# Memory normalised during the output projection, its key tiles spread over two seams, and zeros multiplied before the first product

## The chip, the cores and the metric

The kernel runs on one core of a Trainium2 chip. The metric is the device time of one launch in microseconds; three runs are shown, and their median stands for the kernel. One further execution was profiled, and every row below comes from it. Its clock starts at the beginning of its span.

## What is computed

One token block of 512 positions (x, 512 x 1024) goes through three layers, beside a memory of 256 positions (m, 256 x 1024). Cut to what matters here:

```
hn  = rms_norm(x, mix_pre);   mix = hybrid_mixer(hn)        # mLSTM and GLA, both directions
x   = x + rms_norm(y @ w_out, mix_post)                     # y: the gated heads
x   = x + rms_norm(conv_ffn(rms_norm(x, ffn_pre)), ffn_post)
x   = x + pool_conv_mixer(rms_norm(x, mix2_0))              # 31 taps of convolution, window means
k, v = split(rms_norm(m, mem0) @ wkv)                       # memory: 1024 -> 2 x 1024
x   = x + cross_attention(rms_norm(x, xa0), k, v)           # 4 heads of 256
x   = x + conv_ffn_2(rms_norm(x, ffn2_0))
...                                                         # then MLA, a second memory attention, conv_ffn_2, a last norm
```

All is float32. Every large product is made of three matmuls on rounded halves (a = aH + aL): aH bH + aH bL + aL bH.

## The kernel before, in words

**Layout.** Activations stand transposed, channels on the 128 partitions, in 8 chunks of 128 x 512: XT is x, hnH and hnL the halves of its normalised form, actH and actL the halves of the value to be projected, MIX a result, memT, memH, memL the same for the memory (8 chunks of 128 x 256). The row factor of a norm (rstd) is multiplied in after the product, except in the two places called posts (post0 behind w_out, post1 behind the first feed-forward), where the new x has to be known first.

**Weights.** They come in 343 units, in the order of the table SEQ, through a ring of four places (RING = 4). For each unit SP issues the DMA into raw (line 546) as soon as the place is free; POOL splits it with two instructions, wH (line 631) and wL (line 634), once TensorE has finished the unit four places earlier (split_unit waits for unit_done). For units named in MEMORY ScalarE makes wH (memory_high, line 1590) and POOL only wL. A unit of 1024 columns normally feeds one output tile: 8 chunks x 3 matmuls = 24 matmuls, made by project (lines 744 to 746). Its first `lead` tiles are made together, chunk by chunk, so that each input chunk is used by several tiles as it arrives; for the first feed-forward ff0_gu0 lead is 3. One tile needs one PSUM bank; claim waits until the bank's last user has been evacuated.

**The order of work.** Every engine's program is written out by hand in program order; TILES gives the order of PSUM tiles on TensorE and OWN_BANKS their banks. On POOL the loop over runs of equal units is broken at unit ff0_gu0 number 4 (RING): there odd_low (line 674) makes the low half of the odd input chunks of ff0_gu0, four instructions, and signals hn_ready in chunk order with VectorE, which makes the even ones (low, line 2254).

**The lead-in.** lead_in makes the 48-column gate product (3 matmuls for each chunk), key_query(i, k) chunk k of tile i of a_qk. After the eighth chunk first_sums (lines 804, 811) makes the row sums of squares.

**Seam 0 (post0).** After w_out, TensorE sums the squares of its output (post_sums, lines 1160 and 1162), ScalarE makes the root (post_norm; Ln and Exp behind a table load, lines 1863 to 1867), VectorE the new x chunk by chunk (lines 2432, 2434), ScalarE hnH, VectorE or POOL hnL, and feed_forward(0) begins.

**The memory.** It is loaded after post0; squares, root and norm run beside the first third of feed_forward(0) (memory_norm, the sum of squares as TensorE's tile mem_sums), the halves beside the second third (memory_input, memory_low). Its key tiles (memory_key: 24 matmuls of 256 columns) are made in this order: number 0 ahead of post_sums("post1"), 1 to 3 behind it, 4 to 7 behind pc_in. Then come the value tiles (memory_values(0, 0), (0, 1), each 4 units over 2 banks, 12 matmuls of 512 columns a unit), with pool_group(0) (line 1256) in the second of them; later conv_mean (line 1269).

**Beside pc_in and the memory's tiles** VectorE runs the 31-tap convolution (tap, line 2744, 120 instructions) with window sums and means between its taps. ScalarE at step 6 of its loop waits for the first 62 taps (conv31), then copies two convolution banks (line 1968), fills two window banks (line 1934) and only at step 7 evacuates the first two value tiles (memory_values, line 1919).

```
                if i == 6:
                    act.wait_ge(sig("conv31"), 2 * CONV_K)
```

Of the kernel before, what the change touches and what calls it, by code (L numbers as in the profile page):

```python
# [101 lines left out]
for _n, _c, _w in UNITS:  # L102
# [22 lines left out]
MEMORY += [POS["mem_k0", _i] for _i in range(8)]  # L125
# [9 lines left out]
             "w_out": [0, 1, 2, 5, 6, 7, 0, 1]}  # L135
# [18 lines left out]
TILES += [("w_out", (0, 1, 2)), ("norm_b", (2, 3)), ("w_out", range(3, 8)), ("post0", 1)]  # L154
for _i in range(3):
    if _i == 1:
        TILES += [("mem_k0a", (0,)), ("post1", 1), ("mem_k0a", (1,)), ("pc_in", (4, 8, 5)), ("row_sum3", 1),
                  ("pc_in", (9,)), ("conv", (0, 1)), ("pc_in", (6, 10, 7, 11, 0, 1, 2, 3)), ("conv", (2, 3)),
                  ("mem_k0b", 4), ("mem_v0", 4), ("mem_k1", 8), ("pool", (0, 1)), ("mem_v1", (0, 1)),
# [3 lines left out]
                          "pc_in": [3, 6, 7, 0, 0, 2, 7, 1, 1, 6, 0, 2], "mem_k0a": [4, 5], "mem_k0b": [1, 2, 3, 1],  # L163
# [30 lines left out]
    for _t, _c in enumerate(THIRDS):  # L194
        TILES += [(f"ff{_i}_gu{_t}", 2 * _c)]
        if (_i, _t) == (0, 0):
            TILES += [("ff0_d0", range(4)), ("mem_sums", 1), ("ff0_d0", range(4, 8))]
        else:
            TILES += [(f"ff{_i}_d{_t}", 8 if (_i, _t) != (2, 2) else WHOLE)]
# [12 lines left out]
for _n, _i in [(_n, _i) for _n, _c in TILES for _i in _c]:  # L212
# [13 lines left out]
    elif _n in ("mem_k0a", "mem_k0b"):  # L226
        TILE_DONE[_t] = ("unit", POS["mem_k0", 2 * _i + 1 if _n == "mem_k0a" else 4 + _i] + 1)
# [10 lines left out]
NORMS = ["mix_pre", "ffn_pre", "mem0", "mix2_0", "mem1", "xa0", "ffn2_0", "mix2_1", "xa1", "ffn2_1"]  # L238

SQ_END, _at = {}, 0  # L240
for _n in ("mix_pre", "ffn_pre", "mem", "mix2_0"):
# [26 lines left out]
def key_tile(i):  # L268

    return TILE0["mem_k0a"] + i // 2 if i < 4 else TILE0["mem_k0b"] + i - 4  # L270


def program(nc, x_t, mem_t, positions, weights, pool_w, gla_w2, vecs, consts, masks, out):
    ctx = ExitStack()
    with ctx:
# [113 lines left out]
        rmem = at("rmem", [P, MEM], offset=up2)  # L389
        sinT = at("sinT", [P, NB, 32], offset=up2 + 1088)  # L390
# [101 lines left out]
        def conv_out_tile(c_):  # L492

            return TILE0[("ln_mean", "ln_var")[c_]] if c_ < 2 else TILE0["conv"] + c_

# [239 lines left out]
        def _(pe):  # L735
# [78 lines left out]
            def memory_key(i):  # L814
# [5 lines left out]
                if i > 3 or i % 2 == 0:  # L820
                    claim(n)
                to = psum(n)[:, MEM:2 * MEM] if i in (1, 3) else psum(n)[:, 0:MEM]
# [47 lines left out]
            def feed_forward(f, norm):  # L870
                for t, chunks in enumerate(THIRDS):
# [5 lines left out]
                    if (f, t) == (2, 2):  # L877
# [3 lines left out]
                            after={3: lambda: row_sums(TILE0["mem_sums"], "mem", MEM)} if (f, t) == (0, 0) else {},  # L881
# [67 lines left out]

# [2256 lines left out]
```

## Time and profile before

| what | us |
|---|---|
| median of three runs | 2017.86 |
| lowest, highest | 2017.0, 2018.45 |
| the profiled execution: its own time | 2019.5 |
| its span, first to last instruction | 2017.7 |
| TensorE matmuls busy | 1993.6 (99%) |
| POOL busy | 1448.2 (72%) |
| VectorE busy | 954.0 (47%) |
| ScalarE busy | 616.6 (31%) |
| mean granted TensorE clock | 0.997 |

In the rows, PE is TensorE's matmuls, PEld its weight loads, DVE VectorE, ACT ScalarE. A timeline row gives start, duration, engine, line, operation, output and inputs with their sizes; the bracket at its end is the idle time before it and what ended it. Matmuls are pipelined, so what a matmul costs in a stream is the distance between starts, not its duration.

### The profile page before, as it was taken

The numbers are of one execution on the slowest core, as the hardware profiler recorded it, in microseconds if no ns is written. First come the engines' busy times: TensorE is split into PE (matmuls) and PEld (weight loads), VectorE is DVE, ScalarE is ACT, GpSimd is POOL, SyncE is SP. The second block draws the span as 40 slices with busy tenths as digits, with TensorE's granted clock in tenths as the row PEclk, the third lists the DMA queues.
The fourth block names the chain that finished last, engine by engine and source line by source line (L and its number), as shares of the span: only waits on it lengthen the run. The fifth ranks groups of instructions, "written<-read, shape, count | busy, mean of one in ns | idle before, by whom it ended". The sixth has DMA issues, their size and how long they took to land.

```text
span 2017.7 us, 25748 instructions
## 1 busy us (share of the span) xinstructions
PE 1993.6 (99%) x9490; PEld 1629.8 (81%) x9490; DVE 954.0 (47%) x1578; ACT 616.6 (31%) x1172; POOL 1448.2 (72%) x736
## 2 busy tenths in 40 slices
PE   8999989999999999999999999999999999999998
PEld 6787778888888888788888888877678888888887
DVE  4566544233433898465431332363655653223134
ACT  5454442221013434433210110235743321111012
POOL 7623379777777877874977778687569388787774
PEclk9999999999999999999999999999999999999999
DMA  4741233332323345321333323233013123232322
GB/s 164 145 66 63 74 110 105 95 103 94 95 90 108 105 146 168 105 84 42 115 94 95 103 85 105 74 104 113 11 32 105 53 87 104 94 102 94 101 85 66
DMA packets 58298, 190.79 MB, mean 95 GB/s; under 512 B 6416, under 2 KB 10256, under 8 KB 58096
## 3 DMA queue, kind: packets, MB, share of 16 engines
q1 hardware_dynamic: 54720, 184.42, 30.1%
q10 hardware_dynamic: 3472, 4.88, 0.8%
q8 instruction: 76, 1.25, 0.3%
q14 instruction: 30, 0.25, 0.0%
HBM read 183.50 MB, written 2.10 MB: 92 GB/s over the span
## 4 chain that ended last, share of the span: by engine, by line
PE 98%; DVE 1%; ACT 1%; DMA 0%; POOL 0%; issue 0%; SPq 0%; DVEq 0%; ACTq 0%
PE bank L744 30%; PE bank L746 30%; PE bank L745 30%; PE bank L1465 2%; PE bank L1122 1%; PE bank L1479 1%; PE bank L1495 1%; PE bank L1033 1%; PE bank L804 0%; PE bank L1195 0%; PE bank L1144 0%; DMA raw<-weights 0%; PE bank L977 0%; PE bank L1364 0%; PE bank L1139 0%; PE bank L1278 0%
## 5 line engine op out<-in xcount | busy, mean ns | idle before, releaser
L631 POOL TENSOR_TENSOR wH<-raw,zero 128x1024 fp32r<-128x1024 f32 (+1 forms) x303 | 579.5, 1913 | 389.0 <-PE bank L746 371.8
L634 POOL TENSOR_TENSOR wL<-raw,wH 128x1024 fp32r<-128x1024 f32 (+1 forms) x303 | 719.5, 2375 | 23.8
L744 PE MATMUL bank<-hnH,wH 128*128 128x512 f32 (+1 forms) x1456 | 575.6, 395 | 13.8 <-POOL wL L625 7.4
L745 PE MATMUL bank<-hnL,wH 128*128 128x512 f32 (+1 forms) x1456 | 569.2, 391 | 0.0
L746 PE MATMUL bank<-hnH,wL 128*128 128x512 f32 (+1 forms) x1456 | 569.1, 391 | 0.0
L744 PEld LDWEIGHTS bank<-hnH,wH 128*128 128x128 f32 (+1 forms) x1456 | 274.0, 188 | 77.9 <-DVE hnL L2254 15.5
L746 PEld LDWEIGHTS bank<-hnH,wL 128*128 128x128 f32 (+1 forms) x1456 | 274.0, 188 | 58.8 <-issue 0.9
L745 PEld LDWEIGHTS bank<-hnL,wH 128*128 128x128 f32 (+1 forms) x1456 | 274.2, 188 | 58.5 <-issue 2.1
L744 PE MATMUL bank<-actH,wH 128*128 128x512 f32 (+1 forms) x802 | 309.8, 386 | 0.0
L746 PE MATMUL bank<-actH,wL 128*128 128x512 f32 (+1 forms) x802 | 308.3, 384 | 0.0
L745 PE MATMUL bank<-actL,wH 128*128 128x512 f32 (+1 forms) x770 | 295.7, 384 | 0.0
L2359 DVE TENSOR_TENSOR bank<-bank,rstd 128x512 f32<-128x512 f32 x66 | 46.1, 699 | 283.1 <-PE bank L746 283.1
L744 PEld LDWEIGHTS bank<-actH,wH 128*128 128x128 f32 x802 | 150.7, 188 | 30.1 <-issue 0.5
L746 PEld LDWEIGHTS bank<-actH,wL 128*128 128x128 f32 x802 | 150.7, 188 | 30.0
L745 PEld LDWEIGHTS bank<-actL,wH 128*128 128x128 f32 x770 | 144.7, 188 | 28.9 <-issue 0.2
L1609 ACT ACTIVATE bank<-gpad,VT 128x512 f32<-128x512 f32 x66 | 51.7, 783 | 345.1 <-DVE gpad L2357 345.1
L1612 ACT ACTIVATE cva<-bank 128x512 f32<-128x512 f32 x66 | 39.5, 598 | 369.1 <-DVE bank L2283 369.1
L701 POOL TENSOR_TENSOR wL<-raw,wH 128x1024 fp32r<-128x1024 f32 x32 | 76.6, 2405 | 30.2 <-ACT wH L1590 30.0
L2386 DVE TENSOR_TENSOR XT<-bank,XT 128x512 f32<-128x512 f32 x32 | 22.1, 692 | 135.3 <-PE bank L746 135.3
L2744 DVE SCALAR_TENSOR_TENSOR bank<-glp,VT,bank 128x512 f32<-128x512 f32 x120 | 82.2, 760 | 0.1
L1560 ACT ACTIVATE hnH<-XT,VT 128x512 fp32r<-128x512 f32 x48 | 34.6, 721 | 130.9 <-DVE XT L2823 106.4
L2357 DVE TENSOR_TENSOR gpad<-bank,rstd 128x512 f32<-128x512 f32 x66 | 45.6, 692 | 56.9 <-PE bank L746 56.8
(415 smaller groups left out, 2575.1 us busy)
## 6 DMA issues: line engine op xcount, KB each, us to landing
raw<-weights SPq DMA_DIRECT2D x315, 512.0 KB, 3.5
raw<-weights SPq DMA_DIRECT2D x28, 384.0 KB, 3.0
XT<-x_t SPq DMA_DIRECT2D x8, 256.0 KB, 6.2
XT<-x_t ACTq DMA_DIRECT2D x1, 2048.0 KB, 8.3
maxB<-rowM SPq DMA_DIRECT2D x7, 256.0 KB, 14.6
out<-MIX SPq DMA_DIRECT2D x13, 128.0 KB, 1.8
qkO<-qkA SPq DMA_DIRECT2D x4, 256.0 KB, 4.1
memT<-mem_t ACTq DMA_DIRECT2D x1, 1024.0 KB, 5.4
```

The costliest lines, as they stand in the source:

```text
L631: nc.gpsimd.tensor_tensor(wH[:, slot, 0:w], raw[:, slot, 0:w], nothing.broadcast_to([P, w]), ALU.add)\
L634: nc.gpsimd.tensor_tensor(wL[:, slot, 0:w], raw[:, slot, 0:w], wH[:, slot, 0:w].bitcast(F32), ALU.subtract).then_inc(split, 1)
L701: nc.gpsimd.tensor_tensor(wL[:, slot, 0:w], raw[:, slot, 0:w], wH[:, slot, 0:w].bitcast(F32), ALU.subtract).then_inc(split, 1)
L744: mm(out_, aH, bH, start=first, stop=False)
L745: mm(out_, aH, bL, start=False, stop=False)
L746: return mm(out_, aL, bH, start=False, stop=last)
L1465: last = mm(psum(n)[:, c0 * P:c0 * P + w], QC[0:96, h, b * P:b * P + P], KC[0:96, h, 0:w], start=True, stop=True)
L1609: run(psum(n)[:, :], gpad[:, s_, mid:mid + S], ACT.Identity, bias=v(f"fconv_b{f}", q), scale=v(f"fconv_w{f}", 3 * q + 1)).then_inc(sig("co ...
L1612: free(run(cva[:, s_, :], psum(n)[:, :], ACT.Gelu_apprx_tanh if f == 0 else ACT.Silu), n)
L2357: tt(gpad[:, s_, 2:2 + S], psum(n)[:, :], rstd[:, :], ALU.mult).then_inc(sig("gate_in"), 1)
L2359: tt(psum(n + 1)[:, :], psum(n + 1)[:, :], rstd[:, :], ALU.mult)
L2744: ins = stt(psum(n)[:, :], glp[:, c_, k:k + S], w, psum(n)[:, :], ALU.mult, ALU.add)
```

## The change

1. **Lead-in.** keep_busy multiplies zeros: four matmuls of 16 x 512 before the first real one, as soon as zero is set, and one after chunk 1. key_query(0, k) now trails lead_in by three chunks instead of two, and key_query(1, 0 to 2) comes after it.
2. **Memory early.** ScalarE issues the load of memT just before it loads x back, ahead of w_out. It squares memT into two PSUM banks, VectorE adds the squares into rmem; TensorE's mem_sums (one 256-column product) comes after the fourth w_out tile. memory_halves (ScalarE) and memory_norm (VectorE) then make root, norm and halves between the third and the fourth evacuation of w_out. The steps for this inside feed_forward(0) go, and so does the table load in post0.
3. **Key tiles.** 0 and 1 are made behind post_sums("post0"), 2 ahead of post_sums("post1"), 3 to 5 behind it, 6 and 7 behind pc_in. Units of tiles 0 and 1 now lie between w_out and ff0_gu0 in SEQ. MEMORY holds key units 2 to 5 only: of the others POOL makes both halves. Tiles 0 and 1 are kept in KTA and copied to KT later.
4. **Banks.** w_out, post0, mem_sums, key tiles and ff0_d0 have new banks.

```diff
@@ SEQ
-        SEQ += [("mem_k0", _i) for _i in range(4)]
+        SEQ += [("mem_k0", _i) for _i in range(2, 6)]
...
-        SEQ += [("mem_k0", _i) for _i in range(4, 8)]
+        SEQ += [("mem_k0", _i) for _i in (6, 7)]
...
+    elif _n == "w_out":
+        SEQ += [(_n, _i) for _i in range(_c)] + [("mem_k0", _i) for _i in range(2)]
...
-MEMORY += [POS["mem_k0", _i] for _i in range(8)]
+MEMORY += [POS["mem_k0", _i] for _i in range(2, 6)]
@@ TensorE, lead-in
+            def keep_busy(times, n):
+                for _ in range(times):
+                    mm(psum(n)[0:16, :], zero[:, 0:16], zero[:, 0:1].broadcast_to([P, S]), start=True, stop=True)
+            pe.wait_ge(sig("zero_set"), 1)
+            keep_busy(4, TILE0["cum"])
             for k in range(KD):
                 wait_hn("mix_pre", k)
                 lead_in(k)
-                if k >= 2:
-                    key_query(0, k - 2)
-                if k >= 5:
-                    key_query(1, k - 5)
-            key_query(0, 6)
-            key_query(0, 7)
+                if k == 1:
+                    keep_busy(1, TILE0["cum"])
+                if k >= 3:
+                    key_query(0, k - 3)
+            for k in range(KD - 3, KD):
+                key_query(0, k)
+            for k in range(3):
+                key_query(1, k)
             first_sums()
@@ TensorE, seams
-            project("w_out", actH, actL, ready=mixed_ready, lead=3)
+            project("w_out", actH, actL, ready=mixed_ready, lead=3, after={3: memory_sums})
...
             post_sums("post0")
+            memory_key(0)
+            memory_key(1)
             feed_forward(0, "ffn_pre")
-            memory_key(0)
+            memory_key(2)
             post_sums("post1")
-            for i in (1, 2, 3):
+            for i in (3, 4, 5):
                 memory_key(i)
...
-            for i in range(4, 8):
+            for i in (6, 7):
                 memory_key(i)
@@ ScalarE
+            act.dma_start(memT[:, :, :], mem_t.rearrange("(k p) m -> p k m", p=P)).then_inc(sig("mem_raw"), 16)
             act.dma_start(XT[:, :, :], x_t.rearrange("(k p) s -> p k s", p=P)).then_inc(sig("x_back"), 16)
...
+            for c_ in range(KD):
+                if c_ < 2:
+                    gone_wait(act, TILE0["norm_b"] + 2 + c_)
+                else:
+                    act.wait_ge(sig("mem_added"), c_ - 1)
+                run(memory_bank(c_), memT[:, c_, :], ACT.Square).then_inc(sig("mem_sq"), 1)
...
-                nc.scalar.preload_act_table_set("natural_log_exp_and_others")
+                if post == "post1":
+                    nc.scalar.preload_act_table_set("natural_log_exp_and_others")
...
             for m in range(KD):
+                if m == 3:
+                    memory_halves()
@@ VectorE
+            memory_squares()
             dve.wait_ge(sig("x_back"), 16)
             for m in range(KD):
+                if m == 3:
+                    memory_norm()
                 post_squares("w_out", m)
```

TensorE at the lead-in. Before, behind the first three chunks of the gate product (48 columns) the tiles of a_qk (128 columns) begin:

```order
L744 MATMUL bank<-hnH,wH 48x512
L745 MATMUL bank<-hnL,wH 48x512
L746 MATMUL bank<-hnH,wL 48x512
L744 MATMUL bank<-hnH,wH 128x512
L745 MATMUL bank<-hnL,wH 128x512
```

Now:

```order
L957 MATMUL bank<-zero 16x512 x4
L750 MATMUL bank<-hnH,wH 48x512
L751 MATMUL bank<-hnL,wH 48x512
L752 MATMUL bank<-hnH,wL 48x512
...
L957 MATMUL bank<-zero 16x512
L750 MATMUL bank<-hnH,wH 48x512
```

Five products of zeros are new; the real ones are the same in number.

POOL at seam 0. Before, a unit of 1024 columns is a pair of rows, and the last of the four units ff0_gu0 0 to 3 is followed by the four low halves of odd_low:

```order
L631 TENSOR_TENSOR wH<-raw,zero 128x1024
L633 REGISTER_ALU
L634 TENSOR_TENSOR wL<-raw,wH 128x1024
L718 REGISTER_ALU
L718 COMPARE_AND_BRANCH
L674 TENSOR_TENSOR hnL<-MIX,hnH 128x512 x4
```

Now, from key unit 0 on (the key units are the two pairs ahead of the branch; the pairs left out are ff0_gu0 1 and 2):

```order
L637 TENSOR_TENSOR wH<-raw,zero 128x1024
L640 TENSOR_TENSOR wL<-raw,wH 128x1024
L637 TENSOR_TENSOR wH<-raw,zero 128x1024
L640 TENSOR_TENSOR wL<-raw,wH 128x1024
L724 UNCONDITIONAL_BRANCH
L637 TENSOR_TENSOR wH<-raw,zero 128x1024
L640 TENSOR_TENSOR wL<-raw,wH 128x1024
...
L724 REGISTER_ALU
L724 COMPARE_AND_BRANCH
L680 TENSOR_TENSOR hnL<-MIX,hnH 128x512 x4
```

The two key units stand ahead of the four ff0_gu0 units, and the odd low halves stand behind all of them.

TensorE at seam 0. Before, the products of ff0_gu0 follow the two sums:

```order
L1160 MATMUL bank<-ssq,CT 128x512
L1162 MATMUL bank<-sq,CT 128x512
L744 MATMUL bank<-hnH,wH 128x512
L745 MATMUL bank<-hnL,wH 128x512
L746 MATMUL bank<-hnH,wL 128x512
```

Now 48 products of 256 columns (two key tiles) stand between:

```order
L1179 MATMUL bank<-ssq,CT 128x512
L1181 MATMUL bank<-sq,CT 128x512
L750 MATMUL bank<-memH_140,wH 128x256
L751 MATMUL bank<-memL_142,wH 128x256
L752 MATMUL bank<-memH_140,wL 128x256
```

The same 48 have left the place behind pc_in, ahead of the value tiles.

## Rows read from the trace of the kernel before

**Rows 1.** The page, part 1: busy us, share of the span, instructions.
```profile
PE 1993.6 (99%) x9490; PEld 1629.8 (81%) x9490; DVE 954.0 (47%) x1578; ACT 616.6 (31%) x1172; POOL 1448.2 (72%) x736
```

**Rows 2.** Whom TensorE waited for: total us, times, longest.
```profile
PE bank L744 <- POOL wL L625: 7.4, 1, 7.4
PE bank L744 <- DVE hnL L2254: 6.0, 2, 5.6
```

**Rows 3.** Timeline of the lead-in, PE.
```profile
10.61 0.66 PE L744 MATMUL bank<-hnH,wH 128*48 128x512 f32 x1 [0.47 <-DVE hnL L2254]
...
12.37 0.79 PE L744 MATMUL bank<-hnH,wH 128*128 128x512 f32 x1 [0.24 <-POOL wL L634]
...
15.95 0.49 PE L746 MATMUL bank<-hnH,wL 128*128 128x512 f32 x1
...
25.22 1.02 PE L804 MATMUL bank<-ssq,CT 128*128 128x512 f32 x2
26.08 0.39 PE L811 MATMUL bank<-CT,ssq 128*128 128x1 f32 x3
```

**Rows 4.** Timeline of the lead-in, the other engines.
```profile
0.75 0.11 POOL L608 MEMSET zero<- 128x16 f32 x1 [0.29 <-POOLq L3199]
...
10.94 0.75 DVE L2254 SCALAR_TENSOR_TENSOR hnL<-bank,VT,hnH 128x512 fp32r<-128x512 f32 x1 [0.38 <-ACT bank L1641]
...
21.27 0.69 DVE L2455 TENSOR_TENSOR ssq<-bank,sq 128x512 f32<-128x512 f32 x1
```

**Rows 5.** Timeline of seam 0, PE.
```profile
283.31 0.79 PE L744 MATMUL bank<-hnH,wH 128*128 128x512 f32 x1 [5.57 <-DVE hnL L2254]
...
307.95 0.59 PE L804 MATMUL bank<-ssq,CT 128*128 128x512 f32 x1
```

**Rows 6.** Seam 0 by stretches: us, busy by engine, PEclk, DMA share, GB/s.
```profile
286.00:288.00 2.00, 2.00 (x6) 1.58 (x5) 1.86 (x4) 1.79 (x4) 0.00 (x0) 0.50 0.00 0
...
290.00:292.00 2.00, 2.00 (x10) 1.65 (x9) 1.86 (x3) 1.66 (x3) 0.21 (x1) 1.00 0.00 0
```

**Rows 7.** Timeline of w_out and seam 0, POOL.
```profile
247.55 1.89 POOL L631 TENSOR_TENSOR wH<-raw,zero 128x1024 fp32r<-128x1024 f32 x1 [23.29 <-PE bank L746]
...
277.78 1.89 POOL L631 TENSOR_TENSOR wH<-raw,zero 128x1024 fp32r<-128x1024 f32 x1
...
284.52 1.28 POOL L674 TENSOR_TENSOR hnL<-MIX,hnH 128x512 fp32r<-128x512 f32 x1 [2.43 <-ACT XT L1878]
288.16 1.29 POOL L674 TENSOR_TENSOR hnL<-MIX,hnH 128x512 fp32r<-128x512 f32 x1 [2.35 <-ACT XT L1878]
```

**Rows 8.** Timeline of w_out and seam 0, ACT and DVE.
```profile
265.09 0.60 ACT L1857 ACTIVATE MIX<-bank 128x512 f32<-128x512 f32 x1 [4.35 <-PE bank L746]
...
270.53 0.60 ACT L1857 ACTIVATE MIX<-bank 128x512 f32<-128x512 f32 x1 [4.35 <-PE bank L746]
...
282.51 0.74 DVE L2254 SCALAR_TENSOR_TENSOR hnL<-bank,VT,hnH 128x512 fp32r<-128x512 f32 x1
```

**Rows 9.** Timeline of the first key tile, PE.
```profile
646.60 0.28 PE L744 MATMUL bank<-memH,wH 128*128 128x256 f32 x1
...
649.47 1.02 PE L1160 MATMUL bank<-ssq,CT 128*128 128x512 f32 x2
```

**Rows 10.** Timeline of the value tiles, PE, ACT and DVE.
```profile
749.86 0.40 PE L744 MATMUL bank<-wH,memH 128*128 128x512 f32 x1
...
756.70 1.02 PE L1256 MATMUL bank<-pooled,pwt 128*128 128x512 f32 x2
...
748.99 0.60 ACT L1919 ACTIVATE VM<-bank 128x512 f32<-128x512 f32 x1
...
740.95 5.36 DVE L2744 SCALAR_TENSOR_TENSOR bank<-glp,VT,bank 128x512 f32<-128x512 f32 x8
```

**Rows 11.** The end of the first window mean, DVE, and the stage by stretches.
```profile
756.12 0.17 DVE L2732 TENSOR_TENSOR pooled<-bank,upad 128x16 f32<-128x16 f32 x1
...
720.00:760.00 40.00, 40.00 (x221) 34.69 (x220) 40.00 (x65) 18.73 (x25) 32.94 (x15) 1.00 0.56 173
```

More of the change, by code:

```diff
@@ L195 @@
         TILES += [(f"ff{_i}_gu{_t}", 2 * _c)]
[L196 to L199, printed above, removed]
+        TILES += [(f"ff{_i}_d{_t}", 8 if (_i, _t) != (2, 2) else WHOLE)]
 TILES += [("end0", 3), ("end1", (0,)), ("row_sum_end", (0,)), ("end1", (1, 2)), ("row_sum_end", (1,))]
@@ L1152, in mixed_ready, with memory_sums @@
                 gone_wait(pe, TILE0["y_turn"] + k if k < 4 else TILE0["norm_b"] + k - 4)
-            project("w_out", actH, actL, ready=mixed_ready, lead=3)
+            def memory_sums():
+                n = TILE0["mem_sums"]
+                pe.wait_ge(sig("mem_added"), KD)
+                claim(n)
+                mm(psum(n)[:, 0:MEM], ones, rmem[:, :], start=True, stop=True).then_inc(tile_done, 1)
+            project("w_out", actH, actL, ready=mixed_ready, lead=3, after={3: memory_sums})
             def post_sums(post):
@@ L1617, in feed_forward @@
                     if t == 0 and f == 0:
[L1618 to L1620 removed]
+                        act.wait_ge(mem_in, 32)
                         for m in range(KD):
@@ L1880, in post_norm @@
                         new_square(c_ - 1)
+                if first == 0:
+                    tile_wait(act, key_tile(0))
+                    free(run(KTA[:, :, :], psum(key_tile(0))[:, :].rearrange("p (t m) -> p t m", t=2), ACT.Copy),
+                         key_tile(0))
                 for c_ in range(0 if first == 0 else KD - 1, KD):
@@ L1884, in post_norm, with memory_halves @@
                     new_square(c_)
+            def memory_halves():
+                n = TILE0["mem_sums"]
+                tile_wait(act, n)
+                link(run(psum(n)[:, 0:MEM], psum(n)[:, 0:MEM], ACT.Ln, bias=v("eps"), scale=1.0 / D))
+                run(psum(n)[:, 0:MEM], psum(n)[:, 0:MEM], ACT.Exp, scale=-0.5).then_inc(sig("mem_root"), 1)
+                for c_ in range(KD):
+                    act.wait_ge(sig("mem_normed"), c_ + 1)
+                    high(memH[0][:, c_, :], memory_bank(c_), v("mem0", c_))
+                    run(memT[:, c_, :], memory_bank(c_), ACT.Copy).then_inc(sig("mem_kept"), 1)
             for m in range(KD):
+                if m == 3:
+                    memory_halves()
                 n = TILE0["w_out"] + m
@@ L1939, in window_copy @@
                 run(win[g % 2][:, PADU:], window_bank(g)[:, :], ACT.Copy).then_inc(sig("window_copied"), 1)
-            for i in (0, 2):
+            for i in (2, 4):
                 memory_key(0, i)
+            run(KT[0][:, 0:2, :], KTA[:, :, :], ACT.Copy)
             for c_ in range(4):
@@ L1949, in _ @@
                     memory_input(1)
-            for i in range(4, 8):
-                memory_high(GATES + i)
             for i in range(28):
-                if i < 4:
+                if i in (2, 3):
                     memory_key(0, 4 + i)
```

76 lines of the change are left out of this document (44 added, 32 removed).

## The prediction

> **What bounds the kernel now.** I read the page first: TensorE's matmuls are busy for 99% of the span, all other engines for far less [rows 1]. So time changes only by what TensorE does or waits for, and by its clock. The list of whom TensorE waited for comes next: two waits stand out, 7.4 us for the first split weights, and 6.0 us for hnL, of which one is 5.6 us long [rows 2]. The timeline places them. The first is the start. The second is seam 0: the first product of feed_forward(0) starts at 283.31, after 5.57 us of idle [rows 5]. Behind each gap the clock is low. In the lead-in a product lasts 0.66 us at 10.61 and 0.79 at 12.37, but 0.49 at 15.95, across the rise [rows 3]. At seam 0 the granted clock is 0.50 at 286 to 288 us and 1.00 from 290 on, the levels of 1.2 and 2.4 GHz [rows 6]. What that costs: from 283.31 to the row sums at 307.95 stand 96 matmuls (four tiles). One tile of 24 takes 5.44 us at full clock (two evacuations, 265.09 and 270.53 [rows 8]), so 0.227 us a matmul; 96 need 21.8 us and took 24.6, so **2.9 us** went to the clock. The seam as a whole costs 8.5 us. That is the prize. The question is what stands behind the gap once two key tiles fill it, and what becomes of the place they leave.
>
> **The lead-in.** Before the sums at 25.22 there are 57 real matmuls (24 gate, 24 and 9 for two tiles), and 9 of them are done when the tenth starts at 12.37, released by the split of unit 1 [rows 3]. In the change 48 remain when chunk 3 of hnL is there, at 10.94 + 0.75 = 11.7 [rows 4]; the first three need no unit 1, and the order of the rest lets none wait: chunk 7 is needed at about 17.2. At full clock 48 x 0.227 = 10.9, so the sums start at 22.6 and not at 25.2: **-2.6 us**. The squares they add are ready at 21.27 + 0.69 = 21.96 [rows 4], still in time, though only by 0.7: more than that could not be gained here. The zeros themselves: one float32 product of 512 columns takes 26.08 - 25.22 = 0.86 us at full clock [rows 3], twice that at half; four from 0.9 on (zero is set at 0.86 [rows 4]) end between 4.3 and 7.8. The first real product could start at 7.4 [rows 2], so they cost 0 to 0.4 us there, and the wait of 0.47 us before 10.61 [rows 3] takes that up. The fifth lies in the same wait. Lower bound of the gain: if zeros on 16 columns do not raise the clock, it rises where it did, and the fifth zero (1.7 us at half clock) pushes three matmuls behind 12.4: 0.7 us slower. I take -2.6, since nothing but the clock and the input chunks stands against it. Behind the sums ScalarE's root and VectorE's work start from TensorE's sums, so they move along.
>
> **Seam 0, TensorE.** A key tile takes 649.47 - 646.60 = 2.87 us [rows 9], so two 5.7. Before, TensorE's two sums ended at 283.31 - 5.57 = 277.7 [rows 5]. The mem_sums product moved in costs 0.4 (half an 0.86), so the key tiles run from 278.1 to 283.9 in the clock of before. The first hnL, ready at 282.51 + 0.74 = 283.25 [rows 8], comes no later: its root waited for a table load, which goes. On TensorE's side the gap is closed.
>
> **Seam 0, POOL.** This is what decides. POOL had fallen behind in w_out: from 247.55 to 277.78 it starts seven splits more, one each 4.32 us, and at 277.78 it splits ff0_gu0 unit 3, the fourth [rows 7]. Two key units are now put ahead of those four, without ScalarE's help, since they are not in MEMORY. So at 277.78 POOL begins unit 1; unit 2 ends at 286.4, unit 3 at 290.7, and only then comes odd_low. The third of the tiles made together needs unit 2: TensorE makes chunk 0 of two tiles at 283.9 to 285.3 and of the third at 286.4 to 287.1. Then it needs the low half of chunk 1, from POOL: before it started at 284.52 [rows 7], now at 290.8, ready at 292.1. A new gap of 4.9 us. From there 63 matmuls at 0.227 follow (seven chunks, three tiles), 14.3 us; the chain of later chunks (3.64 us for two, from POOL's starts at 284.52 and 288.16 [rows 7]; TensorE takes 4.1) keeps ahead. The lead of ff0_gu0 ends at 306.4. Before it ended at 307.95 - 5.44 = 302.5. So **+3.9 us**, with 5.7 us of key tiles done in it, and with no fall of the clock yet counted. Bounds: if POOL were never late, the key tiles end at 283.9 and 72 matmuls at full clock at 300.2: -2.3. The upper bound is with the clock's fall, below.
>
> **Memory beside w_out.** The load of 1 MB issued at 231 and 16 short steps of squares and sums are done by about 250, mem_sums is wanted after the fourth tile at 254. Then 16 steps on ScalarE and 16 on VectorE, some 10 us, delay the evacuation of tiles 3 to 5 to about 269; tile 7 ends at 275.8 and no bank is wanted meanwhile. Cost 0. If they took over 20 us, root and hnL of chunk 0 would be late, but POOL's 4.9 us cover the first of that. In feed_forward(0) mem_sums goes: **-0.4**. The halves that leave it were hidden.
>
> **Seam 1.** One key tile ahead of the sums and three behind, as before; all four are units that ScalarE helps with, as before. 0.
>
> **The place they leave.** Behind pc_in two key tiles are missing, so TensorE is 5.7 us earlier against VectorE, which is busy for 40.00 of 40 us there [rows 11]. TensorE's second value group at its second block (749.86) needs a bank that ScalarE frees at 748.99 + 0.60 [rows 10]: 0.3 us of slack. ScalarE is at that evacuation only after its wait for the 62nd tap, which VectorE ends at 740.95 + 5.36 = 746.3 [rows 10], and four copies. Free of a weight copy it could be 0.7 earlier, at 748.9. TensorE arrives at 749.86 - 5.74 = 744.1 and waits 4.8 to 5.4 us. Then 6.84 us of products lead to pool_group(0), whose input is ready at 756.12 + 0.17 [rows 11]: 756.4 instead of 756.70. So of the 5.7 us only **-0.3** comes home; the chain through VectorE is what bounds this stage, and seam 0's filling was paid for by nothing.
>
> **The clock in the new gaps.** Two idles of about 4.9 us are new, where one of 5.57 us had the clock fall at a price of 2.9. What either costs lies between 0 (no fall) and 2.9 (as that row). I take 1.4 for the two together: each as likely to fall as not, and at half the row's price, since the gaps are shorter. **+1.4.**
>
> **Sum:** -2.6 + 3.9 - 0.4 - 0.3 + 1.4 = +2.0 us. Against the profiled execution (span 2017.7, its own time 2019.5) that is 2021.5; that execution lies 1.6 above the median of 2017.86, to which the same change gives **2019.9**. A measurement of this kernel tells 0.2%, 4 us, from no change: I forecast no change.
>
> On the clock the rows show a rise 8.8 us after the first product of the lead-in (7.4 to 16.2 [rows 2, 3]) and one less than 7 us after that of seam 0 [rows 5, 6]. The Trainium skill, TensorE: Matmul & The Clock Gate, Part 1, says that the monitor of activity runs freely and is not started by the kernel, so that the point of change moves between launches; the two unequal delays agree. By that rule my +1.4 is 0 in one launch and up to 5.8 in another, and the sum 2018.5 or 2024.3; it is the ground of the slower rival.
>
> **Rivals.**
> - **POOL is not late, the seam is closed** (20%). For it: it needs only that a low half gets ahead or that splits are faster there. Against: seven starts at even 4.32 us, and the order of the rows. Then -2.6 - 2.3 - 0.4 - 0.3 = -5.6: 2012.3. If also the value tiles did not wait, 4.8 more.
> - **The zeros do not raise the clock** (14%). For it: they fill 16 of 128 columns. Against: TensorE is busy with them all the same. Then +0.7 in place of -2.6: 2023.2 with the clock term, 2021.8 without.
> - **The clock falls in both new gaps at full price** (12%), the rival on the other side. +0.6 + 5.8: 2024.3, slower. It decides from 3.4 us on, both falls together, or one with the zeros failing.
> - **The memory is not ready** (4%): TensorE stands behind mem_sums in w_out for each us that load and squares end behind 254. 3 us of this: 2022.9.
> - My forecast, 50%: between 2016.5 and 2021.9.
>
> **Range and chances.** 2012.5 to 2023.5 takes in most of the first two rivals and leaves out the last of the slow ones and the first rival's lower half. The forecast's own range is 2016.5 to 2021.9. Faster by over 0.2% (below 2013.8): the first rival, 0.19. Slower by over 0.2% (above 2021.9): both falls, half of the zeros' case, a late memory, 0.20. Within: 0.61.
>
> **What would show it.** In the profile of the changed kernel: the row sums of the lead-in at 22.6, with distances of 0.23 before 12 us. ff0_gu0's second chunk waiting about 5 us for POOL's hnL, behind two idle-free key tiles. TensorE waiting about 5 us for ScalarE's evacuation of VM in the second value group, or for pooled. The granted clock at 0.50 behind one or both. I am wrong if the wait on POOL's hnL is under 2 us, if the value tiles run through, or if the sums come at 25.

## The result and the profile after

| | before | changed |
|---|---|---|
| median, 8 runs each | 2018.03 us | 2024.18 us |
| lowest, highest | 2016.61, 2018.45 | 2023.62, 2025.15 |
| profiled execution, its span | 2019.5, 2017.7 | 2024.61, 2022.8 |

The ratio is 1.0031, with an interval of 1.0022 to 1.0040: slower by 6.15 us. The forecast was 2019.9, its range 2012.5 to 2023.5, and no change by its own limit of 0.2%. It was wrong by 4.3 us, the range missed the value by 0.7, and the change is clear of that limit: 0.31% slower.

The page of the changed kernel, part 1 (as [rows 1]), shows hardly anything. TensorE has ten matmuls more, the five products of zeros, each recorded as two. It is busy for 4.6 us more; the rows of the zeros alone last 6.0.

```profile
PE 1998.2 (99%) x9500; PEld 1630.1 (81%) x9500; DVE 938.9 (46%) x1579; ACT 611.5 (30%) x1173; POOL 1455.9 (72%) x740
```

Whom TensorE waited for (as [rows 2]; total us, times, longest) names both new gaps:

```profile
PE bank L750 <- ACT VM L1959: 5.2, 2, 4.7
PE bank L750 <- POOL hnL L680: 4.5, 1, 4.5
PE bank L750 <- POOL wL L631: 2.0, 1, 2.0
PE bank L750 <- POOL wL L640: 1.2, 1, 1.2
```

The timeline of PE gives the stages. Of the changed kernel: the zeros, the first real product, the row sums of the lead-in, post_sums, the two waits of seam 0, the row sums of feed_forward(0), the third row sums, the value tiles, pool_group(0), conv_mean.

```profile
0.91 4.95 PE L957 MATMUL bank<-zero 128*16 128x512 f32 x8 [0.91 <-POOL zero L614]
7.91 0.40 PE L750 MATMUL bank<-hnH,wH 128*48 128x512 f32 x1 [2.04 <-POOL wL L631]
23.05 1.02 PE L810 MATMUL bank<-ssq,CT 128*128 128x512 f32 x2
...
274.02 1.02 PE L1179 MATMUL bank<-ssq,CT 128*128 128x512 f32 x2
284.38 0.50 PE L750 MATMUL bank<-hnH,wH 128*128 128x512 f32 x1 [1.24 <-POOL wL L640]
289.87 0.79 PE L750 MATMUL bank<-hnH,wH 128*128 128x512 f32 x1 [4.52 <-POOL hnL L680]
311.56 1.02 PE L810 MATMUL bank<-ssq,CT 128*128 128x512 f32 x2
...
684.74 1.02 PE L810 MATMUL bank<-ssq,CT 128*128 128x512 f32 x2
752.58 0.79 PE L750 MATMUL bank<-wH,memH 128*128 128x512 f32 x1 [4.73 <-ACT VM L1959]
762.04 1.02 PE L1277 MATMUL bank<-pooled,pwt 128*128 128x512 f32 x2
809.15 1.02 PE L1291 MATMUL bank<-ssq,CT 128*128 128x512 f32 x2
```

The marks of before that are not among the rows ahead: post_sums, the third row sums, conv_mean.

```profile
275.77 0.59 PE L1160 MATMUL bank<-ssq,CT 128*128 128x512 f32 x1
...
681.60 1.02 PE L804 MATMUL bank<-ssq,CT 128*128 128x512 f32 x2
804.02 1.02 PE L1270 MATMUL bank<-ssq,CT 128*128 128x512 f32 x2
```

From these rows, [rows 3], [rows 5] and [rows 11], the way from mark to mark:

| stage | before | changed | difference |
|---|---|---|---|
| start to the lead-in's sums | 25.22 | 23.05 | -2.17 |
| to post_sums | 250.55 | 250.97 | +0.42 (mem_sums moved in) |
| to the row sums of feed_forward(0) | 32.18 | 37.54 | **+5.36** |
| to the third row sums | 373.65 | 373.18 | -0.47 (mem_sums moved out) |
| to pool_group(0) | 75.10 | 77.30 | +2.20 |
| to conv_mean | 47.32 | 47.11 | -0.21 |

The sum is +5.13, and the spans differ by 5.1: nothing happens elsewhere. The two places are seam 0 and the value tiles.

The clock (stretches in us, the column before the last two is the granted clock) was low behind both gaps:

```profile
290.00:292.00 2.00, 2.00 (x5) 1.61 (x6) 1.86 (x3) 0.00 (x0) 1.18 (x1) 0.50 0.65 240
292.00:294.00 2.00, 2.00 (x6) 1.55 (x6) 1.96 (x4) 1.50 (x3) 0.10 (x1) 0.55 0.03 8
294.00:296.00 2.00, 2.00 (x10) 1.61 (x10) 1.86 (x4) 1.51 (x4) 0.44 (x1) 1.00 0.00 0
...
754.00:756.00 2.00, 2.00 (x6) 1.58 (x5) 2.00 (x4) 0.40 (x1) 1.96 (x1) 0.50 0.00 0
756.00:758.00 2.00, 2.00 (x6) 1.51 (x6) 2.00 (x4) 1.14 (x2) 1.68 (x2) 0.50 0.22 31
758.00:760.00 2.00, 2.00 (x11) 1.62 (x9) 2.00 (x6) 0.43 (x1) 1.13 (x1) 1.00 0.60 231
```

TensorE worked from 289.87 to 293.8 and from 752.58 to 758.0 at 1.2 GHz, half of 2.4. Half of 3.9 and 5.4 us is lost on TensorE: 1.95 and 2.7, **4.65 us** where I had put 1.4. So the first suspect was the clock. The experiments show that it is not so simple.

POOL and VectorE in seam 0 of the changed kernel: the fourth ff0_gu0 split, odd_low, and VectorE behind it.

```profile
286.25 2.34 POOL L640 TENSOR_TENSOR wL<-raw,wH 128x1024 fp32r<-128x1024 f32 x1
288.55 1.26 POOL L680 TENSOR_TENSOR hnL<-MIX,hnH 128x512 fp32r<-128x512 f32 x1
...
289.90 0.75 DVE L2293 SCALAR_TENSOR_TENSOR hnL<-bank,VT,hnH 128x512 fp32r<-128x512 f32 x1 [5.99 <-POOL hnL L680]
```

VectorE stood there for 5.99 us, because hn_ready is counted in chunk order: it may not give chunk 2 before POOL gave chunk 1. With it stood every later new x, and its square. My prediction had only looked at TensorE behind POOL.

### The profile page after: what moved, and what is told of

Same layout as the page of the kernel before. It is cut to its first block, busy times and chain, and to the rows that moved or that the text cites. A ratio compares the mean times of both kernels' runs of the same rounds, so it can differ in the third digit from the quotient of the medians.

```text
span 2022.8 us, 25714 instructions
## 1 busy us (share of the span) xinstructions
PE 1998.2 (99%) x9500; PEld 1630.1 (81%) x9500; DVE 938.9 (46%) x1579; ACT 611.5 (30%) x1173; POOL 1455.9 (72%) x740
## 4 chain that ended last, share of the span: by engine, by line
PE 93%; DVE 3%; POOL 1%; issue 1%; ACT 1%; DMA 0%; SPq 0%; POOLq 0%; DVEq 0%; ACTq 0%
PE bank L750 28%; PE bank L752 28%; PE bank L751 28%; DVE bank L2803 2%; PE bank L1486 2%; PE bank L1134 1%; POOL wH L637 1%; PE bank L1500 1%; PE bank L1516 1%; PE bank L1045 1%; POOL wL L640 0%; DVE memL L2293 0%; PE bank L1216 0%; PE bank L1156 0%; PE bank L810 0%
## 5 line engine op out<-in xcount | busy, mean ns | idle before, releaser
L637 POOL TENSOR_TENSOR wH<-raw,zero 128x1024 fp32r<-128x1024 f32 (+1 forms) x307 | 586.7, 1911 | 386.4 <-PE bank L752 369.5
L640 POOL TENSOR_TENSOR wL<-raw,wH 128x1024 fp32r<-128x1024 f32 (+1 forms) x307 | 730.0, 2378 | 24.1
L707 POOL TENSOR_TENSOR wL<-raw,wH 128x1024 fp32r<-128x1024 f32 x28 | 67.1, 2402 | 32.2 <-ACT wH L1611 31.9
```

The source lines that it names most:

```text
L637: nc.gpsimd.tensor_tensor(wH[:, slot, 0:w], raw[:, slot, 0:w], nothing.broadcast_to([P, w]), ALU.add)\
L640: nc.gpsimd.tensor_tensor(wL[:, slot, 0:w], raw[:, slot, 0:w], wH[:, slot, 0:w].bitcast(F32), ALU.subtract).then_inc(split, 1)
L707: nc.gpsimd.tensor_tensor(wL[:, slot, 0:w], raw[:, slot, 0:w], wH[:, slot, 0:w].bitcast(F32), ALU.subtract).then_inc(split, 1)
```

## The experiments

Each is compared with the kernel before on the same chip; its medians there were 2018.16 to 2018.24. The intervals reach about 2 us to either side of a median. "Seam" is the way from post_sums to the row sums of feed_forward(0), less 5.44 us where a fifth tile stands in it (before 32.18, changed 37.54). "Value stage" is the way from the third row sums to conv_mean (before 122.42, changed 124.41).

| run | median | ratio to before, interval | seam | value stage |
|---|---|---|---|---|
| e1 lead-in alone, in before | 2016.51 | 0.9994 (0.9984 to 1.0004) | 30.94 | 122.36 |
| e2 its order alone | 2016.94 | 0.9994 (0.9984 to 1.0003) | 31.22 | 122.37 |
| e3 zeros in seam 0, in before | 2017.77 | 1.0001 (0.9991 to 1.0011) | 31.60 | 122.36 |
| e4 zeros in both gaps, in the change | 2022.74 | 1.0022 (1.0013 to 1.0032) | 37.25 | 122.89 |
| e5 low halves on VectorE | 2024.21 | 1.0029 (1.0018 to 1.0041) | 34.91 | 124.51 |
| e6 values evacuated first | 2024.99 | 1.0034 (1.0022 to 1.0047) | 36.97 | 125.30 |
| e7 e5 and e6 | 2024.04 | 1.0030 (1.0019 to 1.0042) | 34.92 | 125.37 |
| e8 key tiles in the old places | 2015.74 | 0.9986 (0.9977 to 0.9996) | 31.52 | 122.39 |
| e9 e5, row sums a tile later | 2017.97 | 0.9998 (0.9989 to 1.0008) | 30.87 | 123.42 |
| e10 as e6, pool_group(0) one unit later | 2024.31 | 1.0028 (1.0017 to 1.0038) | 38.52 | 123.71 |
| e11 e9 and e10 | 2017.35 | 0.9994 (0.9984 to 1.0004) | 30.88 | 122.87 |
| e12 e8, zeros, sums later | **2014.59** | 0.9979 (0.9970 to 0.9989) | 29.38 | 122.39 |
| e13 e4, sums later | 2021.16 | 1.0015 (1.0006 to 1.0025) | 35.68 | 122.87 |
| e14 e3, sums later | 2016.42 | 0.9992 (0.9983 to 1.0002) | 29.95 | 122.35 |
| e15 e12 without its zeros | 2016.30 | 0.9988 (0.9978 to 0.9997) | 31.15 | 122.40 |

### e1 and e2: the lead-in

e1 puts the new lead-in, zeros and order, into the kernel before; e2 the order alone.

```diff
...
+            pe.wait_ge(sig("zero_set"), 1)
+            keep_busy(4, TILE0["cum"])
             for k in range(KD):
                 wait_hn("mix_pre", k)
                 lead_in(k)
...
+                if k == 1:
+                    keep_busy(1, TILE0["cum"])
+                if k >= 3:
+                    key_query(0, k - 3)
...
```

> The kernel before with the lead-in of the change alone: five zero products and the new order. If the trace of the changed kernel reads right, the row sums of squares start at 23.05 instead of 25.22 and the whole kernel gains the same 2.2 us, about 2015.8. Rival: the gain is eaten by a later wait, and the time stays at 2018.

> The same with the five products of zeros left out, the new order kept. If the zeros raise the clock, the clock rises here only at about 16 us as before and the gain is gone: row sums at 25 to 26 us, 2018 to 2018.5. Rival: the order was what helped, and the sums still come at about 23 us.

Measured: the lead-in alone gains 1.7 us of medians, its order alone 1.2; neither interval excludes no change. The sums stood at 22.89 and 23.57, so e2 came as its rival had it. In e1 the clock had risen by 4.3 us, in e2 only by 12.4. So zeros do raise it, and the rival that said they do not is out. But by the medians the order gives most of the gain; the 0.4 us between e1 and e2 are within their spread.

The size came out smaller than the profile of before promised, and e3, whose lead-in is that of before, tells why. Its timeline:

```profile
12.29 0.50 PE L744 MATMUL bank<-hnH,wH 128*128 128x512 f32 x1 [0.82 <-POOL wL L634]
...
23.96 0.59 PE L804 MATMUL bank<-ssq,CT 128*128 128x512 f32 x1
```

The tenth real product lasted 0.79 us in the profile of before [rows 3] and 0.50 here: the clock had risen before it. The same code has its sums at 25.22, 23.96 and (in e14) 24.34. Seam 0 likewise: e1 has it as before has, with the same 5.57 us of idle, and takes 30.94 instead of 32.18, because the low clock lay earlier:

```profile
282.00:284.00 2.00, 2.00 (x6) 1.62 (x5) 1.96 (x4) 1.30 (x4) 1.28 (x1) 0.50 0.30 119
284.00:286.00 2.00, 2.00 (x10) 1.55 (x10) 1.86 (x3) 1.66 (x3) 0.21 (x1) 0.96 0.00 0
```

There TensorE started again at 280.94 and was at full clock from 284.2; in before it started at 283.31 and was so from 289.2. The point of change moves between executions, so the price of the low clock at this gap was half of 3.3 us here, 1.6, and 2.9 there. By this the profiled execution of before was a dear one.

### e3 and e4: no fall of the clock

e3 multiplies six zeros in seam 0 of before; e4 five in each of the two gaps of the change (its edit is shown; that of e3 has `(6, 0)[k]` and another free bank).

```diff
+            def held(f, norm, k):
+                if f == 0 and k < 2:
+                    if k == 0:
+                        gone_wait(pe, TILE0["w_out"] + 5)
+                    keep_busy((0, 5)[k], TILE0["w_out"] + 5)
+                wait_hn(norm, k)
...
+                        if i == 0 and b == 1 and u0 == POS["mem_v0", 4]:
+                            gone_wait(pe, TILE0["pc_in"] + 3)
+                            keep_busy(5, TILE0["pc_in"] + 3)
```

> The kernel before with six products of zeros (5.2 us) in the 5.57 us gap of seam 0 and nothing else; their results are used by nothing. If the slow products behind the gap come from idleness alone, the granted clock stays at 1.00, row sums of feed_forward(0) come 2.9 us earlier (305.1 instead of 307.95) and the kernel takes about 2015.1. Rival: the zeros on 16 columns do not hold the clock, or they delay the first real product: no gain, 2018 or up to 0.5 us more.

> The changed kernel with five products of zeros in each of its two new gaps: ahead of the wait for chunk 1 in seam 0, and ahead of the wait for ScalarE's evacuation in the value tiles; their results are used by nothing. In the changed kernel's trace the clock is at half for 3.9 us and 5.4 us behind these gaps, 1.95 and 2.7 us lost. If that is the part of the loss that I under-priced, the time falls by 4.6 us, from 2024.2 to 2019.6, and both waits stay. Rival: the loss is the waits themselves or another contention, and the time stays within 1 us of 2024.2.

In e4 the clock stayed at 1.00 from 3.9 us until TensorE's work was done, as wished. Yet only 1.44 us came back, not 4.65, though the executions of the two do not overlap (2022.40 to 2023.08, and 2023.62 to 2025.15). Seam 0 took 37.25 us instead of 37.54. The timeline shows what stood there, and the view by tile what it was:

```profile
310.96 1.13 PE L813 MATMUL bank<-ssq,CT 128*128 128x512 f32 x2 [1.44 <-DVE ssq L2296]
```

```profile
L2296 DVE TENSOR_TENSOR ssq<-ssq,MIX x7: 691/694/2762, 300.6 to 308.6; 128x512 f32<-128x512 f32 x7
```

In before (first line) the same seven additions (minimum, median, maximum in ns, first and last start) were even. In the changed kernel (second line) only the last was long, and done at 305.4 + 2.3 = 307.7; its row sums came at 311.56. TensorE did not wait for them in either:

```profile
L2247 DVE TENSOR_TENSOR ssq<-ssq,MIX x7: 691/692/694, 297.0 to 301.4; 128x512 f32<-128x512 f32 x7
L2286 DVE TENSOR_TENSOR ssq<-ssq,MIX x7: 691/693/2267, 301.0 to 305.4; 128x512 f32<-128x512 f32 x7
```

An addition takes 0.69 us, but up to 2.76 while POOL splits. POOL, of e4:

```profile
302.90 2.36 POOL L637 TENSOR_TENSOR wH<-raw,zero 128x1024 fp32r<-128x1024 f32 x1 [2.77 <-PE bank L752]
305.34 2.72 POOL L640 TENSOR_TENSOR wL<-raw,wH 128x1024 fp32r<-128x1024 f32 x1
```

POOL begins when TensorE has finished a unit: at 302.90 here, at 305.10 in the changed kernel, at 301.49 in before, whose last addition started at 301.4. So a TensorE that keeps its clock releases POOL earlier, POOL runs into the additions, and the row sums wait. The seven additions together took 5.04 us in e10, where POOL begins only behind them, and 5.05 in before; 6.62 in the changed kernel, 10.27 in e4 and 12.29 in e5, the earlier POOL began against them. No run holds POOL back, so this cause is read from the rows alone. e3 missed its 2.9 us in the same way: additions of 10.27 us, 1.48 us of waiting for ssq, 0.6 us of seam won, and a median of 2017.77 for 2018.17, which is no change by its interval. The Trainium skill, SBUF — State Buffer, "SBUF: two separate sides", says that VectorE and GpSimd share one port pair as an exclusive lock, held for a whole instruction, and that a VectorE operation with two SBUF inputs competes for it with a GpSimd operation that reads SBUF. By that rule an addition of 0.69 takes up to one more POOL instruction of 1.9 to 2.4 us. The 2.76 agrees, and POOL's own first half takes 2.36 where it took 1.89 alone [rows 7].

### e5 and e6: the two waits taken away, and e7, both

e5 lets VectorE make all low halves of post0; e6 lets ScalarE evacuate the value tiles first and puts pool_group(0) behind the lead of mem_k1.

```diff
@@ e5
...
-                    for c_ in range(1, KD, 2):
-                        odd_low(c_)
...
-                    if post == "post0" and c_ % 2:
-                        nhn[0] += 1
-                        return
@@ e6
                 if i == 6:
+                    memory_values(0, 0)
                     act.wait_ge(sig("conv31"), 2 * CONV_K)
...
-            memory_values(0, 1, after={2: lambda: pool_group(0)})
+            memory_values(0, 1)
...
-                    after={1: lambda: pool_group(1), 5: lambda: pool_group(2)})
+                    after={1: lambda: pool_group(0), 3: lambda: pool_group(1), 5: lambda: pool_group(2)})
```

> The change, but VectorE makes all eight low halves of post0; POOL's four (odd_low) go, and ScalarE's copies for them. In the profile of the changed kernel VectorE itself stood 5.99 us at 289.90, waiting for POOL's first low half, and with it every later new x. Theory (POOL behind its four splits costs the seam, and the clock and the late row sums follow from it): the 4.5 us wait for POOL's hnL goes, what stays is about 1.2 us for the third unit's split; 66 matmuls at 0.227 from 284.4 and one tile of 5.44 put the row sums at about 304.9 instead of 311.6, no fall of the clock in seam 0, 6 to 7 us less in all: 2017.5 to 2018.5. Rival (the new x, not POOL, bounds the seam; VectorE with 2.2 us a chunk is then slower than POOL and VectorE together): a chain of VectorE waits of some tenths each in the lead, and row sums that wait for ssq: no more than 3 us less, 2021 or above.

> The change, but ScalarE evacuates the first two value tiles ahead of its wait for 62 taps, and the window sums' product pool_group 0 comes after the lead of mem_k1 instead of inside the second value group (pool_group 1 two tiles later). In the profile of the changed kernel conv_mean is 124.4 us behind the third row sums (684.74 to 809.15), in that of before 122.4, and VectorE is done with its taps and sums 118.1 us behind them in before (681.60 to 799.73). Theory (the place the keys left is bound by ScalarE's order and by pool_group's input, not by the amount of VectorE's work): the 4.7 us wait for VM goes, with it the fall of the clock there (2.7), and conv_mean comes at 118 to 119 us behind the row sums: 5.5 to 6.3 us less, 2018 to 2018.7. Rival (VectorE's 40 of 40 us is the bound, as the prediction said: only the clock comes back): pool_group or conv_mean wait for VectorE, 2.0 to 2.7 us less, 2021.5 to 2022.2.

> Both edits (VectorE makes all low halves of post0; value tiles evacuated first, pool_group later). If the two costs are independent, their gains add: 2024.2 - 6.5 - 6 = 2011.7, range 2011 to 2013, faster than before by 0.3%, and the clock never falls in either gap. If TensorE's earlier arrival at the convolution only turns into waiting for VectorE, the second gain is under 3 us and the sum 2015 or above.

All three theories missed; the rival of e5 had named the wait for ssq, and that of e7 a sum above 2015. e5 gained nothing: 2024.21. Its wait for POOL's hnL was gone, TensorE had its four tiles done at 304.7 (I had said 304.9), and then:

```profile
308.63 1.13 PE L807 MATMUL bank<-ssq,CT 128*128 128x512 f32 x2 [3.91 <-DVE ssq L2279]
```

```profile
310.00:312.00 2.00, 2.00 (x7) 1.52 (x6) 0.63 (x5) 1.11 (x2) 1.92 (x2) 0.50 0.54 219
```

The idle time moved by 19 us, from hnL to ssq, and the clock fell behind it all the same. In the profiles the seam is 2.6 us shorter than in the change, and the way from there to the third row sums 1.7 us longer (374.85 for 373.18), which is the low clock, now behind the mark.

e6 lost 0.8 us. The 4.7 us for VM came back in three pieces:

```profile
PE bank L750 <- ACT VM L1959: 2.4, 1, 2.4
PE bank L1277 <- DVE poolL L2811: 2.3, 1, 2.3
...
PE bank L750 <- POOL wL L707: 0.9, 1, 0.9
```

The theory behind it, that the stage is bound by ScalarE's order, falls. What stays of the rival is its bound: VectorE, busy for 20.00 of the 20 us from 740 on, with pooled and poolL in its own order. Its time, 2021.5 to 2022.2, missed too. e7 is the two together, and no better.

### e8: the key tiles in the old places

Lead-in and early memory stay, all that concerns the order of the key tiles is taken back (SEQ, MEMORY, TILES, and):

```diff
             post_sums("post0")
-            memory_key(0)
-            memory_key(1)
             feed_forward(0, "ffn_pre")
-            memory_key(2)
+            memory_key(0)
             post_sums("post1")
-            for i in (3, 4, 5):
+            for i in (1, 2, 3):
                 memory_key(i)
```

> The change with the key tiles back where they were (0 before the sums of post1, 1 to 3 behind them, 4 to 7 behind pc_in, all units shared with ScalarE); the lead-in and the memory beside w_out stay. Theory (moving the key tiles is what cost, the early memory is free): the seam is that of before, with the table load gone but the wait for hnL about 5 us; no wait for VM; 2015.5 to 2017, 7.5 to 8.5 us less than the change. Rival (the early memory costs time of its own, beside w_out or in the start of feed_forward 0): above 2019.

2015.74, as expected: **8.4 us less than the change**, 2.5 less than before. Moving the key tiles is the whole loss; the memory beside w_out cost nothing that the medians show.

### e9: row sums a tile later

As e5, and the row sums of feed_forward(0) wait until one more tile is made.

```diff
-                                after={3 if f == 0 else 1: lambda: row_sums(TILE0[f"row_sum_f{f}"], norm)})
+                                after={4 if f == 0 else 1: lambda: row_sums(TILE0[f"row_sum_f{f}"], norm)})
```

> As e5 (VectorE makes all low halves of post0), and the row sums of feed_forward 0 come after the fifth tile of ff0_gu0 instead of the fourth. In the profile of e5 TensorE had its four tiles done 31.0 us behind post_sums (304.7 against 273.7), as the theory of POOL had it, but then stood 3.9 us for ssq, VectorE's sum of squares, and the clock fell at 309.8 for 3.4 us. Theory (the chain of the new x, its squares and their sum on VectorE is the second bound of seam 0, 34.9 us behind post_sums, and it took the gain of e5): no wait for ssq, row sums 36.4 us behind post_sums with a tile of 5.44 us more in front of them, no fall of the clock; 4.5 to 5.6 us less than e5: 2018.6 to 2019.7. Rival (what e5 gained is lost elsewhere, since e5 measured 2024.2 with its seam 2.6 us shorter in the profile; the later root delays the first gate tile and banks): under 2 us less, 2022.2 or above.

2017.97, 6.2 us less than e5 and than the change, and less than I had expected; the interval about before is 0.9989 to 1.0008. No wait for ssq is left, the clock does not fall there, and the seam takes 36.31 with a tile of 5.44 more in it. That is 30.87, with two key tiles in it, where before took 32.18 without them, and e1 and e2 30.94 and 31.22. So once POOL's hnL is out of the way, the second bound of seam 0 is VectorE's sum of squares, drawn out by POOL's splits. Against e5 the profiles give 4.0 us in the seam and 1.7 behind it; the 1.1 us in the value stage is a low clock of 3.4 instead of 6.8 us, in a place that this edit does not touch.

### e10 and e11: the value tiles, second try

As e6, but pool_group(0) only one unit later (`after={3: ...}`); e11 has e9 as well.

> The change, but the first two value tiles are evacuated ahead of the wait for 62 taps, and pool_group 0 comes after the fourth unit of the second value group instead of the third. In e6, where it came after the lead of mem_k1, the 4.7 us wait for VM came back as 0.9 for POOL, 2.4 for the next VM (ScalarE stood before it for pooled) and 2.3 for poolL, and conv_mean was 125.3 us behind the third row sums, no better than the change's 124.4. Theory (pool_group 0 is bound by pooled, 75.2 us behind the row sums, so only products put ahead of it come home: one unit of 2.7 us; the clock may still fall in the gap that stays): conv_mean 119.9 to 122 us behind the row sums, 2.4 to 4.5 us less: 2019.7 to 2021.8. Rival (VectorE's taps bound conv_mean): 123 or more, 2023 or above.

> e9 and e10 together. If both theories hold, 2024.2 - 5 - 3.5 = 2015.7, range 2014.5 to 2018: all that the change then gains on before is its lead-in, although two key tiles lie in a gap that was idle. Rival: above 2019, then there is a third bound.

e10 gained nothing: 2024.31. The waits were 1.4 for pooled, 3.0 for poolL, 0.9 for a split; the value stage took 123.7. In its profile the clock was also low for 10.2 us at seam 0, where it was 6.8 in the change, and the seam took 38.52. e11 stands 0.6 under e9, within the spread. Its clock did not fall in the value stage, and that took 122.87, just what e4 has with the order of the change and zeros (122.89). The place stays bound by VectorE, and I found no order that brings the 5.7 us home.

### e12 and e15: a version that beats both

e12 is e8 with five zeros in its seam 0 and the row sums a tile later; e15 is e12 without the zeros.

> e8 (key tiles in the old places, new lead-in, memory beside w_out), with five products of zeros in the gap of seam 0 and the row sums of feed_forward 0 after the fifth tile. In e8 the gap was 4.98 us, the clock fell at 279.5 for 6.8 us, and the row sums came 31.5 us behind post_sums. Theory (the clock costs some 2.7 there, and with later sums VectorE's ssq no longer takes that back, as it did in e3): row sums 34.2 us behind post_sums with the fifth tile in front of them (31.5 + 5.44 = 36.9 would be no gain), 2.7 less than e8: 2013.0, range 2012.6 to 2014. Rival (another bound holds, the low halves or a bank): 2015 or above.

> As e12, without the five products of zeros: key tiles in the old places, row sums one tile later. The clock falls in the gap again and TensorE, not ssq, is last at the row sums. Theory (the two edits of e12 pay only together): as e8, 2015.7, range 2015.3 to 2016.2, so 1.1 more than e12. Rival (the later sums alone made e12 faster): 2014.6 to 2015.0.

e12 is the fastest: 2014.59, ratio 0.9979 with an interval of 0.9970 to 0.9989, 3.6 us under before and 9.6 under the change. It was said to come at 2013.0, and its range, up to 2014, missed it; of the 2.7 us that the low clock cost on TensorE in single profiles the medians give back 1.7 (e15 less e12). Its waits no longer have a long one:

```profile
PE bank L750 <- DVE hnL L2295: 1.3, 3, 0.6
PE bank L1098 <- DVE actL L2721: 1.1, 3, 0.4
```

e15 measured 2016.30, 0.6 over e8 and 1.7 over e12. The later sums alone bring nothing where the clock falls, as the theory said; I had the upper end at 2016.2.

### e13 and e14: what the squares cost with POOL in place

The edit of e9's fence, in e4 and in e3.

> As e4 (the change with zeros in both new gaps, so that the clock never falls), but the row sums of feed_forward 0 after the fifth tile. Open since e5 and e9: how much of the change's seam 0 is VectorE's sum of squares, with POOL still making the odd low halves. In e4 the row sums waited 1.44 us for ssq, 37.25 us behind post_sums. Theory (ssq is a second bound there): the wait goes, row sums at 41.2 us with one tile more (5.44) in front of them, 1.4 less than e4: 2021.3, range 2020.9 to 2021.8. Rival (a later root costs as much behind, by late gate tiles and banks): 2022.4 or above.

> As e3 (before, with six products of zeros in its seam 0), but the row sums after the fifth tile. In e3 the clock never fell, yet the row sums came only 0.6 us earlier against post_sums (31.6 instead of 32.2), 1.5 us of them a wait for ssq. Theory (the price of the clock in before, 2.9 us from the rows, was real on TensorE but its return was bounded by VectorE): 1.5 less than e3: 2016.3, range 2015.8 to 2016.8. Rival: within 0.4 of e3.

Both came as the theory had it: 1.6 less than e4 and 1.35 less than e3. The row sums of e13 stand 41.12 us behind post_sums:

```profile
274.15 1.02 PE L1189 MATMUL bank<-ssq,CT 128*128 128x512 f32 x2
...
315.27 1.02 PE L813 MATMUL bank<-ssq,CT 128*128 128x512 f32 x2
```

Less 5.44 that is 35.68. So the change with neither a low clock nor a wait for ssq costs 2021.16, 3.0 us less than the change. The changed kernel itself has no wait for ssq, so these 3.0 us are the price of its two falls of the clock. The squares are what let e4 bring back only 1.4 of them. The change with later sums and no zeros was not run; e15 beside e8 shows that pair for the old places, and there the later sums alone bring nothing.

## Why the prediction was wrong

**The lead-in (-2.6).** Right in kind: sums at 23.05 for 22.6, -2.17 in the profile, -1.7 in the medians (e1). The squares were in time, as said.

**Seam 0, POOL (+3.9).** Right on TensorE: a wait of 4.52 for 4.9, one of 1.24 for the third unit. I had the row sums at 275.8 + 0.4 = 276.2 to 306.4 + 5.44 = 311.8, 35.7 us behind post_sums; e13 has 35.68. The step "the chain of later chunks keeps ahead" looked only at hnL. In the lead-in I asked whether the squares are ready for the row sums; at seam 0 I did not. VectorE stood for 5.99 us with all later x, but that alone does not make the sum late: in e4 seven additions of 0.7 us from 300.6 would end at 305.7, and TensorE's four tiles ended at 309.5. POOL's splits drew them out to 310.9. In the changed kernel this cost nothing, since the low clock made TensorE later still. It cost 1.6 us once the clock was held (e4 less e13), nearly all of what a faster TensorE won there.

**The clock (+1.4).** **This is the step that failed by most: "each as likely to fall as not, and at half the row's price, since the gaps are shorter".** The clock fell behind both gaps, at 4.65 us of TensorE's time, and that made the change 3.0 us slower (2024.18 less the 2021.16 of e13): in the profiles 1.9 at seam 0 (37.54 less 35.68), and 1.5 in the value stage (124.41 less 122.87), where VectorE's work covers the rest of the 2.7. The term is 1.6 us too small. That e4 brings back 1.44, just what I had put, is chance: holding the clock brings up the wait for ssq. The rival "clock falls in both new gaps", at 2024.3, had the mechanism, but its 5.8 us should have been 3.0. That 2024.18 lies so near it is luck, since 2.7 us in the other terms make up the difference.

**The place they leave (-0.3).** The mechanism held: VM 4.73 us late for 4.8 to 5.4, then VectorE. With the clock up, the value stage took 122.89 for 122.42 (e4): +0.5, 0.1 of it ahead of pool_group(0) and 0.35 behind it, for which no run shows the cause. This term is 0.8 off.

**The reference to the median.** The second failure, about a microsecond at each of two places. I took -2.6 and +3.9 from the profiled execution, whose clock changed late at both, and then went 1.6 us down to the median, whose runs lose less there. But the late changes are what the lead-in term sold: the sums of the same lead-in stand at 23.96 and 24.34 in e3 and e14, and seam 0 with unchanged code takes 30.94 and 31.22 in e1 and e2. The loss was counted as gain and subtracted again. By stages: without the clock term I had 2018.5 and e13 measured 2021.16. Of those 2.7 us the value stage is 0.8, the lead-in 0.9 (-1.7 for -2.6), and about 1.0 is seam 0, whose 32.18 in before was 1.0 to 1.2 dearer than that of e1 and e2. The shares of the value stage and of seam 0 are worked out from single profiles, not isolated by a run, and that of the lead-in from medians whose intervals are wider than it.

So 1.6 for the clock and 2.7 make the 4.3 us. The range was too short because its slow end held one mechanism at a time.

## What to carry to other kernels

When a gap is filled with work, follow every engine that waits in it, not only the one that is to be fed: here the sum of squares was the second bound, and a faster TensorE made it later through POOL. Before a wait is taken away, ask what is late next, and move that consumer as well; e5 alone gave nothing, with the sums a tile later it gave 6.2 us. Take the gain of a change that removes a clock loss from several executions, since one profile may hold an unlucky one.

## What the runs showed of the hardware

- Additions on VectorE with both inputs in SBUF took 0.69 us alone (before) and up to 2.76 us beside POOL's splits (e4). I had priced POOL's splits only by the units that they make.
- With products of zeros on 16 columns in the gaps the granted clock stayed at 1.00, which is 2.4 GHz. In e3, e4, e12, e13 and e14 it does not fall until TensorE's work is done.
- With zeros in the lead-in and in the gaps the runs lie close: e12 from 2014.36 to 2015.17, e4 from 2022.40 to 2023.08, e13 within 1.2 us. Those of the change lie within 1.5, those of e14, whose lead-in has no zeros, within 2.4, and those of before from 2016.61 to over 2020.
- What a fall of the clock costs is not read from the length of the gap before it: the same 5.57 us of idle cost 1.6 us in e1 and 2.9 in before, by how much of TensorE's work fell into the time at 1.2 GHz.
